# Turning x without its RMS root in front of the HGRN stage, with the root applied to the projections' results

**Profile.** How to read it: one execution, slowest core, us unless ns; L and a number is a source line. 1 busy time by engine, 2 the same in 40 slices (tenths; PEclk the granted TensorE clock), 3 DMA queues, 4 the chain that set the end, 5 groups by cost and what they waited for, 6 DMA issues and landing times.

```text
span 1443.3 us, 20747 instructions
## 1 busy us (share of the span) xinstructions
PE 1343.5 (93%) x7946; PEld 1130.7 (78%) x7946; DVE 1006.4 (70%) x1345; ACT 592.9 (41%) x796; POOL 13.1 (1%) x23
## 2 busy tenths in 40 slices
PE   5986979999999979999969998999999999999997
PEld 1763668888798868888869987888888777888886
DVE  1767487988978787767776784866668655576665
ACT  2533443433435544343354322533337553443332
POOL 0000000000000000000000000000000000000000
PEclk6998989999899989999989999999999999999999
DMA  9753437878457445665525330555554330455540
GB/s 381 273 205 116 148 104 286 331 283 311 169 207 254 147 161 212 226 225 196 212 91 207 143 117 1 204 198 190 194 178 142 118 117 25 166 204 198 190 164 30
DMA packets 45791, 264.18 MB, mean 183 GB/s; under 512 B 5399, under 2 KB 7063, under 8 KB 19994
## 3 DMA queue, kind: packets, MB, share of 16 engines
q1 hardware_dynamic: 32624, 218.19, 41.7%
q10 hardware_dynamic: 13102, 45.09, 9.1%
HBM read 260.89 MB, written 1.05 MB: 181 GB/s over the span
## 4 chain that ended last, share of the span: by engine, by line
PE 80%; DVE 11%; ACT 4%; issue 2%; DMA 2%; SPq 0%; POOL 0%; DVEq 0%; ACTq 0%; POOLq 0%
PE banks L556 16%; PE banks L558 15%; PE banks L557 15%; PE banks L872 14%; PE banks L875 7%; PE banks L828 2%; DMA A<-ada_w 2%; DVE w_lo L1741 2%; PE banks L1166 2%; ACT w_hi L1208 1%; PE banks L775 1%; PE banks L722 1%; DVE X L2147 1%; PE banks L757 1%; DVE bn L2150 1%
## 5 line engine op out<-in xcount | busy, mean ns | idle before, releaser
L1741 DVE TENSOR_TENSOR w_lo<-raw,w_hi 128x2048 fp32r<-128x2048 f32 x193 | 439.7, 2287 | 132.3 <-ACT w_hi L1208 127.4
L1208 ACT ACTIVATE w_hi<-raw 128x2048 fp32r<-128x2048 f32 x193 | 368.4, 1914 | 231.3 <-PE banks L558 205.0
L872 PE MATMUL banks<-hT,w_hi 128*128 128x512 f32 x896 | 280.9, 395 | 0.0
L556 PE MATMUL banks<-w_hi,R 128*128 128x512 f32 (+1 forms) x624 | 245.9, 394 | 8.2 <-DVE R L1784 4.8
L557 PE MATMUL banks<-w_lo,R 128*128 128x512 f32 (+1 forms) x624 | 242.6, 389 | 0.0
L558 PE MATMUL banks<-w_hi,R 128*128 128x512 f32 (+1 forms) x624 | 242.5, 389 | 0.0
L875 PEld LDWEIGHTS banks<-hT,w_lo 128*128 128x128 f32 x896 | 168.3, 188 | 39.2
L875 PE MATMUL banks<-hT,w_lo 128*128 128x256 f32 x896 | 176.1, 278 | 0.0
L556 PE MATMUL banks<-hT,w_hi 128*128 128x256 f32 x536 | 158.6, 296 | 4.3 <-DVE hT L2177 1.8
L558 PE MATMUL banks<-hT,w_lo 128*128 128x256 f32 x536 | 154.2, 288 | 0.0
L557 PE MATMUL banks<-hT,w_hi 128*128 128x256 f32 x536 | 154.2, 288 | 0.0
(11 more groups left out here) (253 smaller groups left out, 1520.1 us busy)
## 6 DMA issues: line engine op xcount, KB each, us to landing
raw<-stream SPq DMA_DIRECT2D x193, 1024.0 KB, 4.9
A<-ada_w ACTq DMA_DIRECT2D x73, 512.0 KB, 5.4
A<-ada_w SPq DMA_DIRECT2D x6, 1024.0 KB, 17.1
raw<-ada_w SPq DMA_DIRECT2D x3, 1024.0 KB, 7.9
A<-ln_g ACTq DMA_DIRECT2D x4, 512.0 KB, 4.1
A<-ln_b ACTq DMA_DIRECT2D x4, 512.0 KB, 5.8
A<-ada_w SPq DMA_DIRECT2D x1, 1536.0 KB
A<-A SPq DMA_DIRECT2D x20, 64.0 KB, 3.5
```

The costliest lines, as they stand in the source:

```text
L556: pe.matmul(o, lh, rh, start=start, stop=False, skip_group_check=True)
L872: pe.matmul(two(B[2 * kp + a]), wh[:, kt, P * a:P * a + P], hT[:, :, kt, :], start=kt == 0, stop=False, skip_group_check=True)
L1208: act.activation(w_hi[:, s, :], raw[:, s, :], ACT.Copy).then_inc(hi_done, 1)
L1741: v.tensor_tensor(w_lo[:, s, :], raw[:, s, :], w_hi[:, s, :], ALU.subtract).then_inc(lo_done, 1)
```

**Timings so far.**

| what | value |
|---|---|
| time, median of 3 | 1440.98 us (1438.95 to 1443.44) |
| profiled execution, its own time | 1445.13 us |
| its span in the profile | 1443.3 us |
| busy in the span | PE 1343.5 us (93%), DVE 1006.4 (70%), ACT 592.9 (41%) |
| chain that ended last, by engine | PE 80%, DVE 11%, ACT 4%, issue 2%, DMA 2% |
| boundary: last down product starts / first projection product starts | 724.69 / 737.35 us |
| granted TensorE clock, 725 to 737 / 737 to 739 / 739 to 741 / 741 to 743 us | 0.60 / 0.50 / 0.50 / 0.97 |
| the boundary in front of the attention stage: clock 394 to 396 / 396 to 398 / 398 to 400 / 400 to 402 us | 0.50 / 0.50 / 0.55 / 1.00 |
| from 756 to 804 us: busy PE / DVE / ACT of 48.00 us | 48.00 / 30.09 / 21.38 |
| ScalarE's tanh of the forget projections starts at | 781.29, 787.05, 792.81, 798.57 us |
| ScalarE's first read of a silu projection starts at | 758.25 us |
| level 0 on TensorE starts at | 804.29 us |

**Reference program.**

```python
# end of the first block's last layer, then the first layer of the second block
x = layer_norm(DN_ALPHA * x + gate * y, ln_g, ln_b)          # x: 256 tokens x 1024
xn = rmsnorm(x, hgrn_norm)        # x * rsqrt(mean(x*x) + EPS) * gain, root per token
q = silu(xn @ w_q)
forget = lb + (1.0 - lb) * sigmoid(xn @ w_f)
log_f = log(forget); k = 1.0 - forget
v = xn @ w_i
# chunked gated recurrence over the tokens from q, k, v, log_f -> o
gate = silu(xn @ w_g)
h = x + (rmsnorm(o, g_norm) * gate) @ w_o
```

**Change tried.** The column vectors `sc_c`, `bi_c` become ln_g * gain and ln_b * gain. Tile 0 and tile 1 are transposed as layer-normalised rows, and ScalarE or VectorE multiplies and adds these columns on the way out of PSUM; the RMS root is not in `hT`. The root is computed for both tokens tiles at once, from the squares of x, late in the boundary. The w_i results are read by ScalarE with the root as a scale per token, two instructions in place of one; the w_g results with half the root, four instructions in place of two. The q and forget results have the tokens along the free axis: for them a diagonal of half roots is spread over the partitions by one product with ones ("token_row"), and VectorE multiplies the PSUM bank by that row; ScalarE's tanh then reads SBUF, its copy is gone, and VectorE's last operations of a projection become a step of their own ("bend") behind the `rest` of that projection.

The diff, cut to its core:

```diff
--- before.py
+++ after.py
...
         def hg_steps():
-            value = lambda u, j: fills(u, "N", "h", "plain", [arena(H_V, TT, D)[:, :, 256 * j:256 * j + 256]])
-            s = [("hg_start",)] + value(HG, 0) + rest(HG + 4) + value(HG + 1, 1) + rest(HG + 5)
+            value = lambda u, j: fills(u, "N", "h", "value", [arena(H_V, TT, D)[:, :, 256 * j:256 * j + 256]])
+            s = [("hg_start",)] + value(HG, 0) + rest(HG + 4) + value(HG + 1, 1) + rest(HG + 5) + [("token_row",)]
             for j in range(4):
-                s += fills(HG + 2 + j, "T", "h", "silu", [A[:, H_Q + 512 * j:H_Q + 512 * (j + 1)]]) + rest(HG + 6 + j)
+                f = fills(HG + 2 + j, "T", "h", "silu", [A[:, H_Q + 512 * j:H_Q + 512 * (j + 1)]])
+                s += f + rest(HG + 6 + j) + [("bend",) + f[0][1:]]
                 if j == 1:
                     s += [("clear",)]
             for j in range(4):
-                s += fills(HG + 6 + j, "T", "h", "forget", [j]) + rest(HG + 10 + j)
+                f = fills(HG + 6 + j, "T", "h", "forget", [j])
+                s += f + rest(HG + 10 + j) + [("bend",) + f[0][1:]]
             between = [value(HG + 10 + j, 2 + j) for j in range(2)]
             between += [fills(HG + 12 + j, "N", "h", "gate", [arena(H_G, TT, D)[:, :, 256 * j:256 * j + 256]])
                         for j in range(4)]
...
             ("rows", 1, 1), ("mlp", 1, M1, None, 3)]
-        STEPS += bound(3, "lnrms", M1 + 31, own("hgrn"), lead=(HG, HG + 1)) + hg_steps()
+        STEPS += bound(3, "lnrms", M1 + 31, mod, lead=(HG, HG + 1)) + hg_steps()
...
                 n["fill"] += 1
-                key = {"plain": "plain", "rope": "rope"}.get(reader, "e")
+                key = {"plain": "plain", "value": "plain", "rope": "rope"}.get(reader, "e")
                 n[key] += 1
                 held[b] = ({"plain": fill_read, "rope": turn_f, "e": e_done}[key], n[key])
                 ready[(u, part)] = ({"plain": fill_read, "rope": roped, "e": silu_done}[key], n[key])
+                if reader in ("silu", "forget"):
+                    n["z"] += 1
+                    held[b] = (z_done, n["z"])
+                if u == HG + 2:
+                    pe.wait_ge(token_root, 1)
+                    claim(2)
+                    pe.matmul(B[2][:, 0:256], ones[:, :], A[:, H_DIAG:H_DIAG + 256], start=True, stop=True).then_inc(token_spread, 1)
+                    held[2] = (token_row, 1)
 
             def turn_latent(c, name):
 
...
-                        if what == "lnrms":
-                            n["norm"] += 1
-                            n["half"] += 1
                         groups(0)
-                        n["norm"] += what == "lnrms"
                         if units:
                             lead(units)
...
-                    if reader == "plain":
+                    if reader == "value":
+                        act.wait_ge(token_root, 1)
+                        for t in range(TT):
+                            ins = act.activation(dst[:, t, :], bank[:, 256 * t:256 * t + 256], ACT.Identity,
+                                                 scale=rstd[:, 2 + t:3 + t], bias=zero8[:, 0:1])
+                        ins.then_inc(fill_read, 1)
...
                             act.wait_ge(silu_done, n["e"] - 1)
-                        if reader == "silu":
-                            act.activation(dst, bank[:, :], ACT.Copy, scale=0.5)
-                        elif reader == "gate":
-                            act.activation(dst, two(bank[:, :]), ACT.Copy, scale=0.5)
-                        act.activation(e, bank[:, :], ACT.Tanh, scale=0.5).then_inc(e_done, 1)
+                        if reader == "gate":
+                            for t in range(TT):
+                                y = bank[:, 256 * t:256 * t + 256]
+                                act.activation(dst[:, t, :], y, ACT.Identity, scale=nw[:, 0, t:t + 1], bias=zero8[:, 0:1])
+                                ins = act.activation(e[:, 256 * t:256 * t + 256], y, ACT.Tanh, scale=nw[:, 0, t:t + 1])
+                        else:
+                            act.wait_ge(z_done, n["e"] + 1)
+                            ins = act.activation(e, dst if reader == "silu" else e, ACT.Tanh)
+                        ins.then_inc(e_done, 1)
                         n["e"] += 1
...
                     if what == "lnrms":
                         normalise(0, False)
-                        square(0)
-                        normalise(0, True)
-                        normalise(1, False)
+                        act.wait_ge(col_ready, b + 2)
                         turned(0, 0, *scales)
                         turned(1, 1, *scales)
-                        square(1)
                         ahead(last_unit - 1)
-                        normalise(1, True)
+                        normalise(1, False)
                         n["pair"] += 1
                         turned(3, 3, *scales)
                         ahead(last_unit)
+                        square(0)
+                        square(1)
                     for t in range(TT if what != "lnrms" else 0):
                         if b >= 4 and t == 0:
                             square(t)
...
                         n["x"] += 1
                 elif kind == "mlp":
                     mlp(a[0], a[1], a[2], a[3])
+                elif kind == "token_row":
+                    act.wait_ge(token_spread, 1)
+                    act.activation(A[:, H_SCALE:H_SCALE + 256], B[2][:, 0:256], ACT.Copy).then_inc(token_row, 1)
                 elif kind == "hg_start":
...
                             root(t, 1, root_out)
-                        if what == "lnrms" or b >= 4:
+                        else:
                             root(t, 1, rstd_ready)
+                    if what == "lnrms":
+                        root(2, 2, root_out)
 
 
         @block.vector
         def _(v):
...
+
+            def bend(reader, dst):
+
+                i = n["e"]
+                e = A[:, H_E + 512 * (i % 2):][:, 0:512]
+                n["e"] += 1
+                v.wait_ge(e_done, n["e"])
+                if reader == "silu":
+                    v.scalar_tensor_tensor(out=dst, in0=e, scalar=1.0, in1=dst, op0=ALU.add, op1=ALU.mult).then_inc(silu_done, 1)
+                elif reader == "gate":
+                    link(v.scalar_tensor_tensor(out=dst, in0=two(e), scalar=1.0, in1=dst, op0=ALU.add, op1=ALU.mult))
+                    if i == 8:
+                        v.wait_ge(ld_gn, 16)
+                    g4 = dst.rearrange("p t (h v) -> p t h v", v=P)
+                    gb = gn_r.unsqueeze(1).unsqueeze(1).to_broadcast([P, TT, 2, P])
+                    v.tensor_tensor(g4, g4, gb, ALU.mult).then_inc(silu_done, 1)
+                else:
+                    f, k = A[:, H_F + 512 * dst:][:, 0:512], A[:, H_K + 512 * dst:][:, 0:512]
+                    for q in range(2):
+                        c, m = slice(256 * q, 256 * q + 256), 2 * dst + q
+                        (link if q else mark)(v.tensor_scalar(
+                            f[:, c], e[:, c], lb_c[:, 1, m:m + 1], lb_c[:, 0, m:m + 1], ALU.mult, ALU.add))
+                    v.tensor_scalar(k, f, -1.0, 1.0, ALU.mult, ALU.add).then_inc(silu_done, 1)
...
+                        n["z"] += 1
+                        v.wait_ge(unit_done, u + 1)
+                        v.wait_ge(token_row, 1)
+                        v.tensor_tensor(two(z), two(B[n["fill"] % 2][:, :]),
+                                        A[:, H_SCALE:H_SCALE + 256].unsqueeze(1).to_broadcast([P, 2, SEQ]), ALU.mult).then_inc(z_done, 1)
+                    n["fill"] += 1
+                    if reader == "gate":
+                        bend(reader, dst)
+                elif kind == "bend":
+                    bend(a[5], a[6])
                 elif kind == "rope":
                     tmp, turned_at, dst, w = a
                     r = n["rope"]
...
                         c, q = slice(4, 8) if b in RAW else slice(0, 4), slice(P, 2 * P)
-                        if what == "ln":
+                        if what in ("ln", "lnrms"):
...
                         continue
                     if what == "lnrms":
+                        g_c, b_c = (vec[:, COL[c] + 3 * KT:COL[c] + 4 * KT] for c in ("ln_g", "ln_b"))
+                        gain = vec[:, COL["hgrn"]:COL["hgrn"] + KT]
+                        mark(v.tensor_tensor(sc_c[:, :], g_c, gain, ALU.mult))
+                        v.tensor_tensor(bi_c[:, :], b_c, gain, ALU.mult).then_inc(col_ready, 1)
                         residual(0)
                         row_root(0, False)
-                        residual(1, (0,))
+                        residual(1)
+                        split_part(0, 0)
+                        row_variance(1, False)
+                        split_part(0, 1)
+                        row_shift(1)
+                        half(False)
                         normalised()
```

(57 more changed lines are left out.)

**Outcome.** Change in run time: +0.78%.

The changed kernel takes 1453.87 us (median of 6, 1448.29 to 1459.28), the kernel before 1441.26 us (median of 6, 1438.64 to 1446.09). The ratio is 1.0078, with a 95% interval of 1.0058 to 1.0099: the change costs 8 to 14 us. The profiled execution's own time is 1453.03 us, its span 1451.2 us.

What follows compares the result with a forecast made beforehand. It took two chains to bound the kernel: serial VectorE and ScalarE at the boundary, then a full TensorE. Terms -2 + 2 + 8.5 + 1.5 + 0.5 = +10.5 us gave 1451.5 us, range 1445 to 1457.

Steps and rivals of the forecast that it cites:

- The earlier products of the boundary: At the boundary: tile 0's products start eight microseconds earlier, but the first bank's read ends only 2 us earlier, -2 us.
- The clock behind the lull: After about 6 us of idle TensorE before the third projection: 4 to 6 us at granted clock 0.50, +2 us.
- The ring: Silu and forget projections: VectorE-ScalarE turns of 6.2 and 6.75 us against TensorE's 5.76 delay level 0, +8.5 us.
- Clock at level 0: At level 0: TensorE's idle time while waiting for the last bend costs clock again, +1.5 us.
- gates, spread product: Gate reads, four instead of two per gate, and the product that spreads the roots: together +0.5 us.

**Why the prediction was right.**

**The main cause.** The kernel is slower, by 12.6 us in the medians and by 8 to 14 us in the ratio's interval, chiefly because the change makes a closed ring over two engines in the q and forget projections. VectorE multiplies the bank by the token row. ScalarE's tanh waits for that. ScalarE's rounding of the next weights (`w_hi`) stands behind the tanh in its program order. VectorE's rest of these weights (`w_lo`) waits for `w_hi`. VectorE's last operations of the projection (the "bend") stand behind `w_lo`, and the next multiply behind the bend. One turn measured 6.08 us for a silu projection and 6.58 us for a forget projection, where TensorE needs 5.76. Level 0, the first level of the recurrence, needs the last bend. TensorE waited 6.5 us for it and then ran at half clock: the level took 5.54 us instead of 3.57.

With the bend alone put back in front of `w_lo`, all other work of the change kept, the kernel took 1443.38 us (ratio to the kernel before 1.0025, where the changed kernel has 1.0078). With `w_hi` alone put in front of the tanh it took 1444.81 us (1.0017). So either cut gives back 5 to 6 thousandths, about 8 to 9 us. With the bend alone moved behind `w_lo` in the kernel before, where the tanh reads the bank itself, it took 1444.07 us (1.0002).

**The earlier products of the boundary: right.** The boundary is the layer norm, root and transposition in front of this stage. The forecast was that its first products start about 8 us earlier and that 2 us of it survive, because the third projection needs a bank whose read stands behind the constants of the HGRN stage and two `w_lo` on VectorE. Measured: 8.16 us, and 1.79 us. VectorE did not get 8 us less to do; it got a new queue of roots, diagonals and splits in front of the same constants. TensorE stood idle for 7.1 us in front of the third projection, where about 6 were forecast and the kernel before has 0.6. In the kernel with the bend in front this lull is 7.1 us too; with one `w_lo` moved behind the constants in addition it was 4.9 us.

**The clock behind the lull: right within what it varies.** +2 us was forecast from half clock behind earlier lulls. In the changed kernel the granted clock was 0.50 from 748.1 to about 752 us, after 7.1 us without a product, so half of 4 us was lost, 2 us. In the kernel with the bend in front it lasted about 6 us, with `w_hi` in front and with the moved `w_lo` 3 to 4 us. The Trainium skill says in "TensorE: Matmul & The Clock Gate", Part 1, that "the default state is throttled, and activity releases the throttle". These traces agree: the clock was 0.50 behind each of these four lulls of 4.9 to 7.1 us, and 1.00 some microseconds later.

**The ring: right in mechanism, a little large in size.** Forecast turns were 6.2 and 6.75 us, measured 6.08 and 6.58. The forecast's own terms add up to 6.19 and 6.70. Most of the rest is that neighbouring VectorE operations start up to 0.1 us before the one in front has ended in the records, so summing durations overcounts. The last bend was forecast 55 us after the end of the first silu projection; from the product with the ones that follows it (755.63) to level 0 (809.81) it is 54.2 us. Against the 46 us of the kernel before, the forecast's 55 would be 9 us, and it entered 8.5. The 9.6 us lost between the third projection and level 0 (61.72 us against 52.09) are these: 6.5 us of wait at level 0, 0.6 us for a bank, 2 us of half clock at the start, 0.6 us for the product with the ones. So the term for the ring, forecast as 8.5 us, was mis-sized by 1.4: its two waits are 7.1 us.

**Clock at level 0, gates, spread product.** +1.5 us was forecast for the clock; level 0 to level 1 took 11.30 us (809.81 to 821.11) instead of 9.33, so +1.97. For the gates and the spread product +0.5 us was forecast, and it was 1.3. The product with the ones took 0.60 us. The four reads of the last gate took ScalarE 1.75 us (858.45 to 860.20) where two took 1.09, and the wait of TensorE behind them grew from 0.96 to 1.62 us, +0.66. A term was missing: the kernel before had a lull of its own at the end of the levels, with granted clock 0.50 from 868 to 870 us, where 16 output products took 3.64 us in the chain. The changed kernel had 1.00 there and took 2.05, so 1.6 us came back. In the kernel with `w_hi` in front of the tanh they took 3.58 us at half clock, so this looks like a matter of the execution and not of the change. Of the 9.8 us lost by level 1, 9.8 + 0.7 - 1.6 = 8.9 us were left at the second row sum of the HGRN output.

**The sum.** Forecast +10.5 us (1451.5 us, range 1445 to 1457), measured 1453.87 us. The one trace of each kernel holds +8.9 us in this stage; the timed ratio gives +8.4 to +14.3 us. What the medians have above the trace, 3.7 us, was not traced to a place, and executions of one kernel differ by more than that (1448.29 to 1459.28). That the sum came so near is in part luck, since its errors cancel: the ring 1.4 us too large and 1.6 us missing at the end of the levels on one side, 0.5 us too little for the clock and 0.8 us for the gates and the product on the other. The difference of the medians is 2.1 us above the forecast, the trace 1.6 us below it. Nor is it settled whether the kernel with the bend in front is as fast as before: its traced stage is (153.8 against 153.9 us), its timed interval is +0.1 to +7.2 us.

**What to carry to other kernels.**

When an operation is inserted between TensorE's bank and its reader, draw the program order of every engine through one step and look for a path that comes back to where it began: its length is the step's floor, however idle the engines in it are (VectorE was 70% busy in both kernels). A repeated idle time of one length, here 2.58 us in each turn, that two engines give to each other is its sign, and swapping two entries in one engine's order can open it or make it shorter than the pace: with the bend in front of `w_lo` a forget turn took 5.47 us instead of 6.58. The Trainium skill, in "Perfetto Trace Analysis", Optimization Strategy, takes the same gap repeating on the engine that should be saturated as a possible lack of SBUF or PSUM for the next tile. Here the repeated gap is on VectorE, no buffer was added, and the order alone turned it in a forget turn from 2.58 us into two of 0.78 and 0.60 us.

A gain at the head of a serial stretch is worth what the last of several waits behind it leaves: 8.16 us at the first product were 1.79 us at the third projection.

**What the runs showed of the hardware.**

The half clock behind TensorE's lull in front of the third projection did not last alike: from the first product behind it about 3, 4, 4 and 6 us, in four executions (one of each kernel with the change in it) whose lulls were 4.9, 7.1, 7.1 and 7.1 us. A short lull can also pass without it: the same stretch at the end of the levels, behind an idle time of 2.1 us, ran at 0.50 in the kernel before (868 to 870 us) and at 1.00 in the changed one (876 to 878 us). A single trace can thus be off by 1 to 3 us at such places, which is the size of the terms argued here.
